# Small retention and sample products issued between the big products of the memory chunks

## Chip, cores and metric

The kernel runs on all 8 cores of one Trainium2 chip, each with its own share of the tokens. The metric is the device time of the slowest core, in microseconds (us).

## What is computed

The reference is one layer of a hybrid decoder for a prompt group (1024 tokens) and a sample group (8 sequences of 4 tokens) that share the weights. The mixer adds sliding-window attention and a gated retention; then come cross-attention over 256 memory tokens and a squared-ReLU MLP. What matters here is the retention, and the keys and values of the memory:

```python
def retention_chunk(state, q, k, v, log_g):
    ...
    inner = jnp.einsum('blhd,bshd->bhls', q, k) * decay[None]
    o = jnp.einsum('bhls,bshe->blhe', inner, v)
    ...
    o = o + jnp.einsum('blhd,bhde->blhe', q, state) * xi[None, :, :, None]
    ...
    new_state = jnp.exp(log_g * L)[None, :, None, None] * state + jnp.einsum('bshd,sh,bshe->bhde', k, zeta, v)
    return o, new_state

def memory_kv(mem, g_mem, w_xk, w_xv):
    mn = rms_norm(mem, g_mem)
    mk = (mn @ w_xk).reshape(B, N_MEM, N_X_HEADS, X_HEAD_DIM)
    mv = (mn @ w_xv).reshape(B, N_MEM, N_X_HEADS, X_HEAD_DIM)
```

The retention output is normalized per head (mean, variance), gated, and goes with the attention output through w_out. The sample group's window attention (4 tokens, 8 heads, so 32 rows of scores) is computed beside it.

## The kernel before

Each core has 128 prompt tokens and 4 sample tokens, T = 132 columns, with features on the partitions. The weights stream in as chunks of 1024 x 256 (1 MB), in the order of CHUNKS. Each chunk is split in two: ScalarE copies it to a rounded part (`hi`, tile whi, L499), VectorE subtracts that from the raw chunk (`lo`, tile wlo in bf16, L1156), and TensorE multiplies both. There are three split buffers and four raw ones; SP loads a chunk into a raw buffer once `lo` of the chunk four places before has freed it.

A memory chunk (`mem_keys`, L920, for mk0 to mk3; `mem_values`, L935, for mv0 to mv3) is 48 big products of the full 128 x 128 array by 256 columns: for each half m, 16 with whi (L927, L928) and then 8 with wlo (L932; `lo_there` waits for `lo`). It makes 256 output rows in a pair of PSUM banks, 0 and 1 or 2 and 3. The small products write banks 4 to 7.

All engines run an order that is written out by hand, and meet through semaphores. TensorE's order around the change is: own("g1"), the memory norm sum (`norm_sum`, L775: eight instructions with a matrix of ones), twelve transposes (L912 to L917, through `turn`, L720), mk0, the inner products of the retention (L959, L960), the sample's scores (L966, L967), mk1, the retention output (L975 to L978), the products for the new states (L983, L984), the transposes of the sample's probabilities, mk2, the mean sums over the retention output (L993), the sample's attention output (L1001, L1002), mk3, two transposes of the memory norm, the square sums of the retention output (L1014), mv0, mv1, mv2 and the w_out chunks. Every f32 product is two instructions. The shapes of the small ones, as weight rows x weight columns: L959 64 x 128, L960 64 x 4, L966 and L967 128 x 32, L975, L976, L978, L993 and L1014 128 x 128, L977 4 x 128, L983 128 x 64, L984 4 x 64, L1001 128 x 64, L1002 4 x 64.

ScalarE's order in this stretch: pieces of the attention output, the root of the memory norm (`root(1, ...)`, L522 and L523, behind the norm sum), hi(mk0), copies of the transposed values (semaphore turn2_kept), SiLU of g0 and g1 (L606), hi(mk1), hi(mk2), hi(mk3), the exponentials of the sample's scores, copies of the retention output, copies of the sample's transposed probabilities (s_pT), hi(mv0), the squares (L621), the sample's output (L623), hi(mv1), the roots of the retention norm.

VectorE's: lo(mk0), `invert(2, ...)` for the memory norm, the scaling of g1, krz and krs (L1335, L1336), lo(mk1), lo(mk2), the keeping of mk0, the decay of the inner products (L1342, L1344), the sample's maxima, lo(mk3), the keeping of mk1, the sample's probabilities, the new states, lo(mv0), the keeping of mk2, the centring (L1376), lo(mv1), the keeping of mk3, and `invert(4, ...)`, which begins with the reciprocal of L1167 on tile rdev. Behind it stand the rest of the retention norm, lo of the w_out chunks and the residual sums.

Of the kernel before, what the change touches and what calls it, by code (L numbers as in the profile page):

```python
# [26 lines left out]
P = 128  # L27
D = 1024
KB = D // P
SEQ = 1024  # L30
DT = 4
# [150 lines left out]
def layer(nc, io):  # L182
    with ExitStack() as ctx:
# [533 lines left out]
        def _(pe):  # L717
# [190 lines left out]

            pe.wait_ge(S("unit_evacuated"), EV["v1"])
            pe.wait_ge(S("norm_mean"), 2)  # L910
            for h in range(RH):
                turn(ps[:, 5, h * P:(h + 1) * P], zr[:, 4 + h, 0:P])  # L912
                mm = turn(ps[0:DT, 7, h * P:(h + 1) * P], zr[:, 4 + h, P:T])
            mm.then_inc(S("turn2"), 1)
            for j in range(2):
                turn(ps[:, 6, j * P:(j + 1) * P], zr[:, 2 + j, 0:P])
                mm = turn(ps[0:DT, 6, (2 + j) * P:(3 + j) * P], zr[:, 2 + j, P:T])  # L917
            mm.then_inc(S("turn2"), 1)

            def mem_keys(j):  # L920
# [12 lines left out]
                mm.then_inc(S("unit_done"), 1)  # L933

            def mem_values(j):  # L935
                name = f"mv{j}"
                begin(name, name)
                s, b = C[name] % N_SPLIT, bank_pair(name)
                for m in range(2):
                    c = slice(m * P, (m + 1) * P)  # L940
                    for k in range(KB):
                        pe.matmul(ps[:, b + m, 0:CW], mhi[:, k, c], whi[:, s, k, :], start=k == 0, stop=False)
                        pe.matmul(ps[:, b + m, 0:CW], mlo[:, k, c], whi[:, s, k, :], start=False, stop=False)
                    if m == 0:
# [4 lines left out]

            pe.wait_ge(S("mem_hi"), 1)  # L950
            pe.wait_ge(S("mem_lo"), 2)
            mem_keys(0)

            pe.wait_ge(S("state_made"), 1)
            pe.wait_ge(S("turn2_kept"), 2)
            for h in range(RH):
                r = slice(h % 2 * RQ, (h % 2 + 1) * RQ)
                j, b = h // 2, 4 + h % 2
                pe.matmul(ps[:, b, j * P:(j + 1) * P], zr[r, 2 + j, 0:P], zr[r, j, 0:P], start=True, stop=True)  # L959
                mm = pe.matmul(ps[0:DT, b, 2 * P + j * DT:2 * P + (j + 1) * DT], zr[r, 2 + j, P:T], zr[r, j, P:T], start=True, stop=True)  # L960
            mm.then_inc(S("ret_inner"), 1)

            pe.wait_ge(S("ret_kz"), 2)
            pe.wait_ge(S("qm_made"), 2)
            pe.wait_ge(S("cache_k_loaded"), 16)
            pe.matmul(ps[0:S32, 6, 0:WIN], qm[:], kcT[:], start=True, stop=True)  # L966
            pe.matmul(ps[0:S32, 6, WIN:WIN + DT], qm[:], kvcat[:, 0, 2 * P:], start=True, stop=True).then_inc(S("s_scores"), 1)  # L967
            mem_keys(1)

            pe.wait_ge(S("ret_decayed"), 4)  # L970
            pe.wait_ge(S("ret_q"), 3)
            pe.wait_ge(S("state_loaded"), 16)
            for h in range(RH):
                v = slice(h * RV, (h + 1) * RV)
                pe.matmul(ps[:, 5, h * P:(h + 1) * P], vrt[:, v], inner[:, h, :], start=True, stop=False)  # L975
                pe.matmul(ps[:, 5, h * P:(h + 1) * P], state[:, h // 2, :], rqx[:, h, 0:P], start=False, stop=True)  # L976
                pe.matmul(ps[:, 4, h * DT:(h + 1) * DT], vrs[:, v], inner_s[:, h, :], start=True, stop=False)  # L977
                mm = pe.matmul(ps[:, 4, h * DT:(h + 1) * DT], sst[:, h // 2, :], rqx[:, h, P:T], start=False, stop=True)  # L978
            mm.then_inc(S("ret_out"), 1)
            for h in range(RH):  # L980
                r = slice(h % 2 * RQ, (h % 2 + 1) * RQ)
                v = slice(h * RV, (h + 1) * RV)
                pe.matmul(ps[r, 7, h // 2 * RV:(h // 2 + 1) * RV], krz[:, h, :], vrt[:, v], start=True, stop=True)  # L983
                mm = pe.matmul(ps[r, 7, (2 + h // 2) * RV:(3 + h // 2) * RV], krs[:, h, :], vrs[:, v], start=True, stop=True)  # L984
            mm.then_inc(S("state_added"), 1)
            pe.wait_ge(S("s_probs"), 1)
            turn(ps[:, 6, 0:S32], ssc[:, 0:WIN])
            turn(ps[0:DT, 6, S32:2 * S32], ssc[:, WIN:]).then_inc(S("s_turned"), 1)
            mem_keys(2)

            pe.wait_ge(S("ret_kept"), 2)
            for i in range(2):
                mm = pe.matmul(ps[:, 4 + i, 0:2 * T], ones, ro[:, 2 * i:2 * i + 2, :].rearrange("p h t -> p (h t)"), start=True, stop=True)  # L993
            mm.then_inc(S("norm_summed"), 1)

            pe.wait_ge(S("s_pT"), 2)
            pe.wait_ge(S("cache_v_loaded"), 16)
            for kv in range(NKV):
                r = slice(kv * HD, (kv + 1) * HD)
                c = slice(kv * G * DT, (kv + 1) * G * DT)  # L1000
                pe.matmul(ps[r, 6, 0:G * DT], vc[:, r], psT[:, c], start=True, stop=False)  # L1001
                mm = pe.matmul(ps[r, 6, 0:G * DT], stok[:, 1, r], pnT[:, c], start=False, stop=True)  # L1002
            mm.then_inc(S("s_out"), 1)
            mem_keys(3)

            pe.wait_ge(S("s_kept"), 1)
            pe.wait_ge(S("norm_rstd"), 2)
            for a in range(2):
                mm = turn(ps[:, 6, a * P:(a + 1) * P], mem_rstd[:, a * P:(a + 1) * P])
            mm.then_inc(S("mem_rstd_turned"), 1)  # L1010

            pe.wait_ge(S("ret_squared"), 1)
            for i in range(2):
                mm = pe.matmul(ps[:, 4 + i, 0:2 * T], ones, rsq[:, 2 * i:2 * i + 2, :].rearrange("p h t -> p (h t)"), start=True, stop=True)  # L1014
# [609 lines left out]
```

## Time and profile before

| what | us |
|---|---|
| median of 3 runs (355.77 to 356.71) | 355.83 |
| the profiled execution | 356.58 |
| its span on the slowest core, core 2 | 354.8 |
| spans of all cores | 351.1 to 354.8 |
| busy time in that span: TensorE (PE) | 329.5 |
| VectorE (DVE) | 211.7 |
| ScalarE (ACT) | 158.0 |
| GpSimd (POOL) | 32.2 |

Times in the rows are microseconds from the start of core 2's span, if no other core is named. A row of a timeline merges like instructions that follow one another (x12): its second number runs from the first start to the last end. Ends of products on TensorE are modelled and include the time in the pipeline, so distances are best read from start to start. The idle time before a row stands in brackets, with what ended it. PEclk is the granted clock of TensorE: 1.00 is 2.4 GHz, 0.50 is 1.2 GHz.

### The profile page before, as it was taken

How to read it: one execution, taken by the hardware profiler on the slowest of the kernel's cores; microseconds unless marked ns; L12 is line 12 of the kernel's file. 1: busy time of each engine (PE TensorE's matmuls, PEld its weight loads, DVE VectorE, ACT ScalarE, POOL GpSimd, SP SyncE). 2: the span in 40 equal slices, each digit the busy share in tenths (PEclk: the TensorE clock that was granted, in tenths of full speed). 3: DMA queues.
4: the chain of work that ended last, by engine and by line, in shares of the span. 5: the costliest groups of instructions: out<-in, count | busy, mean ns of one | idle time of the engine just before them, and what ended most of it. 6: DMA issues, size and time to landing. Idle time of an engine off the chain costs nothing.

```text
span 354.8 us, 6370 instructions; the slowest of 8 cores (351.1 to 354.8 us)
## 1 busy us (share of the span) xinstructions
PE 329.5 (93%) x2726; PEld 303.9 (86%) x2726; DVE 211.7 (60%) x299; ACT 158.0 (45%) x230; POOL 32.2 (9%) x36
## 2 busy tenths in 40 slices
PE   7796999999998999999988899978799999999991
PEld 5686998899897897899988789978799999999990
DVE  1346387774195892279999996698999920000004
ACT  1455057473207543255487545779589720000001
POOL 0000000000920001000060000240000000111200
PEclk9699899999999986999999999999899999999998
DMA  6999449994307764340794658399999999992001
GB/s 100 335 334 329 179 116 310 290 344 172 118 17 200 274 229 157 120 125 11 261 307 163 259 197 257 126 292 324 342 345 339 347 336 345 346 314 103 2 2 61
DMA packets 13788, 78.30 MB, mean 221 GB/s; under 512 B 1784, under 2 KB 2304, under 8 KB 5824
## 3 DMA queue, kind: packets, MB, share of 16 engines
q1 hardware_dynamic: 13312, 77.21, 65.6%
q0 software_dynamic: 304, 0.66, 0.5%
q8 instruction: 22, 0.36, 0.5%
q10 hardware_dynamic: 144, 0.03, 0.1%
q14 instruction: 6, 0.05, 0.0%
HBM read 76.69 MB, written 1.33 MB: 220 GB/s over the span
## 4 chain that ended last, share of the span: by engine, by line
PE 73%; DVE 17%; ACT 3%; issue 3%; DMA 3%; POOL 1%; SPq 0%; DVEq 0%
PE ps L1142 16%; PE ps L741 14%; PE ps L751 7%; DVE wlo L1156 6%; PE ps L818 6%; PE ps L810 6%; PE ps L927 3%; DMA krg<-w_in 3%; PE ps L928 3%; PE ps L932 2%; DVE a_hl L1416 2%; PE ps L775 2%; PE ps L801 1%; PE ps L1060 1%; PE ps L1083 1%
## 5 line engine op out<-in xcount | busy, mean ns | idle before, releaser
L1156 DVE TENSOR_TENSOR wlo<-raw,whi 128x2048 bf16<-128x2048 f32 x34 | 77.5, 2285 | 11.9 <-ACT whi L499 11.7
L499 ACT ACTIVATE whi<-raw 128x2048 fp32r<-128x2048 f32 (+1 forms) x35 | 64.7, 1858 | 19.8 <-PE ps L751 10.1
L741 PE MATMUL ps<-a_hl,whi 128*128 128x264 f32 x448 | 64.0, 294 | 2.0 <-DVE tmp L1503 2.0
L741 PEld LDWEIGHTS ps<-a_hl,whi 128*128 128x128 f32 x448 | 57.7, 191 | 3.3 <-issue 2.7
L751 PE MATMUL ps<-a_bf,wlo 128*128 128x132 bf16 x448 | 32.3, 224 | 6.0 <-DVE wlo L1156 6.0
L1510 DVE TENSOR_TENSOR tmp<-ps,rstd 128x264 f32<-128x264 f32 x4 | 1.7, 433 | 54.2 <-PE ps L1142 54.2
L751 PEld LDWEIGHTS ps<-a_bf,wlo 128*128 128x128 bf16 x448 | 26.9, 99 | 8.2 <-DVE wlo L1156 4.5
L1142 PE MATMUL ps<-hid,raw 128*128 128x132 f32 x256 | 29.2, 276 | 0.0
L1142 PE MATMUL ps<-hid,raw_mlp 128*128 128x132 f32 x256 | 29.1, 276 | 0.0
L1142 PEld LDWEIGHTS ps<-hid,raw 128*128 128x128 f32 x256 | 29.0, 190 | 0.0
L1142 PEld LDWEIGHTS ps<-hid,raw_mlp 128*128 128x128 f32 x256 | 29.0, 190 | 0.0
L713 ACT ACTIVATE sq<-x 128x264 f32<-128x264 f32 x1 | 0.4, 423 | 56.9 <-DVE x L1512 56.9
L818 PE MATMUL ps<-pri_kw,pri_x 128*128 128x256 f32 x112 | 25.7, 382 | 0.0
L810 PE MATMUL ps<-krg,pri_xt 128*128 128x256 f32 x112 | 25.4, 381 | 0.0
L810 PEld LDWEIGHTS ps<-krg,pri_xt 128*128 128x128 f32 x112 | 20.9, 190 | 3.3 <-issue 0.3
L453 POOL TENSOR_TENSOR sq<-x 128x264 f32<-128x264 f32 x11 | 11.2, 1018 | 136.0 <-DVE x L1512 91.0
L818 PEld LDWEIGHTS ps<-pri_kw,pri_x 128*128 128x128 f32 x112 | 20.8, 190 | 2.6
L927 PE MATMUL ps<-mhi,whi 128*128 128x256 f32 x64 | 19.0, 326 | 0.4 <-ACT whi L499 0.4
L1156 DVE TENSOR_TENSOR wlo<-raw_mlp,whi 128x2048 bf16<-128x2048 f32 x8 | 18.3, 2290 | 1.2 <-ACT whi L499 1.1
L741 PE MATMUL ps<-b_hl,whi 128*128 128x264 f32 x128 | 17.7, 289 | 1.2 <-DVE x L1409 0.9
L928 PE MATMUL ps<-mlo,whi 128*128 128x256 f32 x64 | 18.2, 314 | 0.0
L741 PEld LDWEIGHTS ps<-b_hl,whi 128*128 128x128 f32 x128 | 16.1, 188 | 1.7 <-issue 1.6
(250 smaller groups left out, 502.3 us busy)
## 6 DMA issues: line engine op xcount, KB each, us to landing
raw<-w_up SPq DMA_DIRECT2D x8, 1024.0 KB, 10.7
raw_mlp<-w_up SPq DMA_DIRECT2D x8, 1024.0 KB, 14.3
raw<-w_dn SPq DMA_DIRECT2D x8, 1024.0 KB, 12.1
raw_mlp<-w_dn SPq DMA_DIRECT2D x8, 1024.0 KB, 11.2
raw<-w_in SPq DMA_DIRECT2D x5, 1024.0 KB, 15.2
raw<-w_mk SPq DMA_DIRECT2D x4, 1024.0 KB, 14.5
raw<-w_mv SPq DMA_DIRECT2D x4, 1024.0 KB, 6.4
raw<-w_out SPq DMA_DIRECT2D x4, 1024.0 KB, 6.3
```

What stands on the lines that cost most here:

```text
L453: pool.tensor_tensor(q, h, h, ALU.mult).then_inc(S("h_squared"), 1)
L499: return act.activation(out, in_, ACT.Copy, scale=scale)
L741: pe.matmul(ps[:, b + m, 0:w], whi[:, s, k, m * P:(m + 1) * P], hl[:, k0 + k].rearrange("p a t -> p (a t)"), start=first and k == 0, stop= ...
L751: mm = pe.matmul(ps[:, b + m, 0:w], wlo[:, s, k, m * P:(m + 1) * P], bf[:, k0 + k, :], start=False, stop=last and k == KB - 1, skip_group_ ...
L775: mm = pe.matmul(ps[:, bank, 0:w], ones, src[:, k, 0:w], start=i == 0, stop=i == len(blocks) - 1)
L810: mm = pe.matmul(ps[:, bank_pair(f"pk{n}"), 0:RH * RQ], pri_xt[n % 3][:, k, :], krg[:, k, :], start=k == 0, stop=k == KB - 1)
L818: mm = pe.matmul(ps[:, 4 + f // 2, f % 2 * 2 * P:(f % 2 + 1) * 2 * P], pri_x[n % 4][:, f * P:(f + 1) * P], pri_kw[n % 2][:], start=n == 0 ...
L927: pe.matmul(ps[:, b + m, 0:NM], w, mhi[:, k, :], start=k == 0, stop=False)
L928: pe.matmul(ps[:, b + m, 0:NM], w, mlo[:, k, :], start=False, stop=False)
L932: mm = pe.matmul(ps[:, b + m, 0:NM], wlo[:, s, k, m * P:(m + 1) * P], mbf[:, k, :], start=False, stop=k == KB - 1)
L1142: mm = pe.matmul(ps[:, b + i, 0:T], w[:, k, i * P:(i + 1) * P], hid[:, g * KB + k, :], start=g == 0 and k == 0, stop=g == 3 and k == KB - ...
L1156: dve.tensor_tensor(wlo[:, c % N_SPLIT], raw_of(c), whi[:, c % N_SPLIT].bitcast(F32), ALU.subtract).then_inc(S("w_lo"), 1)
```

## The change

The memory norm sum goes ahead of own("g1"). Each run of small products between two chunks becomes a generator, and mem_keys and mem_values take one step of it behind each of their big products, as long as there are steps. The transposes go into the first half of mk0, the inner products and the sample's scores into the first half of mk1, the retention output into the first half of mk2 and the state products and transposes of the probabilities into its second half, the mean sums into the first half of mk3 and the sample's output into its second, and the two transposes and the square sums into mv0. The products for the states are put in another order among themselves. On VectorE lo("mk2") moves behind the decays.

```diff
-            own("g1", a_hl, a_bf)
-
             pe.wait_ge(S("mem_squared"), 2)
             norm_sum(mem_sq, NM, range(KB // 2))
-
-            pe.wait_ge(S("unit_evacuated"), EV["v1"])
-            pe.wait_ge(S("norm_mean"), 2)
-            for h in range(RH):
-                turn(ps[:, 5, h * P:(h + 1) * P], zr[:, 4 + h, 0:P])
...
+            own("g1", a_hl, a_bf)
+
+
+            def turns():
+
+                pe.wait_ge(S("unit_evacuated"), EV["v1"])
+                pe.wait_ge(S("norm_mean"), 2)
+                for h in range(RH):
+                    turn(ps[:, 5, h * P:(h + 1) * P], zr[:, 4 + h, 0:P])
+                    yield
...
-            def mem_keys(j):
+            def mem_keys(j, *between):
+
                 name = f"mk{j}"
                 begin(name, name)
                 s, b = C[name] % N_SPLIT, bank_pair(name)
                 for m in range(2):
+                    steps = between[m]()
                     for k in range(KB):
                         w = whi[:, s, k, m * P:(m + 1) * P]
                         pe.matmul(ps[:, b + m, 0:NM], w, mhi[:, k, :], start=k == 0, stop=False)
+                        next(steps, None)
                         pe.matmul(ps[:, b + m, 0:NM], w, mlo[:, k, :], start=False, stop=False)
+                        next(steps, None)
                     if m == 0:
                         lo_there(name)
                     for k in range(KB):
                         mm = pe.matmul(ps[:, b + m, 0:NM], wlo[:, s, k, m * P:(m + 1) * P], mbf[:, k, :], start=False, stop=k == KB - 1)
-                mm.then_inc(S("unit_done"), 1)
...
+                        next(steps, None)
...
+            def inner_products():
+
+                pe.wait_ge(S("state_made"), 1)
+                pe.wait_ge(S("turn2_kept"), 2)
+                for h in range(RH):
+                    r = slice(h % 2 * RQ, (h % 2 + 1) * RQ)
+                    j, b = h // 2, 4 + h % 2
+                    pe.matmul(ps[:, b, j * P:(j + 1) * P], zr[r, 2 + j, 0:P], zr[r, j, 0:P], start=True, stop=True)
+                    yield
+                    mm = pe.matmul(ps[0:DT, b, 2 * P + j * DT:2 * P + (j + 1) * DT], zr[r, 2 + j, P:T], zr[r, j, P:T], start=True, stop=True)
...
+                    yield
...
+            def states_added():
+
+                for j in range(2):
+                    for k, v, c in ((krz, vrt, j), (krs, vrs, 2 + j)):
+                        for half in range(2):
+                            h, r = 2 * j + half, slice(half * RQ, (half + 1) * RQ)
+                            mm = pe.matmul(ps[r, 7, c * RV:(c + 1) * RV], k[:, h, :], v[:, h * RV:(h + 1) * RV], start=True, stop=True)
+                            if h == RH - 1 and c == 3:
+                                mm.then_inc(S("state_added"), 1)
+                            yield
+                pe.wait_ge(S("s_probs"), 1)
+                turn(ps[:, 6, 0:S32], ssc[:, 0:WIN])
+                yield
+                turn(ps[0:DT, 6, S32:2 * S32], ssc[:, WIN:]).then_inc(S("s_turned"), 1)
...
             pe.wait_ge(S("mem_hi"), 1)
             pe.wait_ge(S("mem_lo"), 2)
-            mem_keys(0)
...
+            mem_keys(0, turns, nothing)
+            mem_keys(1, inner_products, nothing)
+            mem_keys(2, retention_out, states_added)
+            mem_keys(3, retention_mean, sample_out)
+            mem_values(0, retention_squares)
             mem_values(1)
             mem_values(2)
...
             lo("mk1")
-            lo("mk2")
             kept("mk0", mkT[:, 0:2, :])
             dve.wait_ge(S("ret_inner"), 1)
...
+            lo("mk2")
             dve.wait_ge(S("s_scores"), 1)
```

The generators that are left out here (retention_out, retention_mean, sample_out, retention_squares) hold the same products and waits as before, with a yield behind each product.

## Rows read from the trace of the kernel before

**Rows 1.** The chain of waits of core 2, in order of time: start us, us, what.

```profile
154.21 0.91 PE ps L1014 x4
...
156.40 3.46 DVE rdev L1167
...
197.05 2.22 PE ps L1060 x8
```

**Rows 2.** Stretches of core 2: us, each engine's busy us, granted clock (PEclk), DMA share, GB/s.

```profile
122.70:124.00 1.30, 1.30 (x6) 1.30 (x7) 1.30 (x1) 1.30 (x1) 0.00 (x0) 0.56 0.00 0
...
126.00:127.00 1.00, 1.00 (x10) 0.82 (x10) 1.00 (x1) 0.98 (x2) 0.00 (x0) 0.87 0.00 0
...
136.00:138.40 2.40, 2.40 (x11) 1.15 (x10) 0.15 (x1) 0.00 (x0) 0.00 (x0) 0.60 0.46 195
...
142.00:143.50 1.50, 1.50 (x11) 1.10 (x9) 0.94 (x1) 0.00 (x0) 0.00 (x0) 0.56 0.00 0
```

**Rows 3.** TensorE (PE) in time order: start us, us, instruction, count [idle before].

```profile
112.28 1.50 PE L720 MATMUL ps<-tab,zr 128*128 128x128 f32 x12 [1.02 <-ACT sq L523]
...
114.19 0.36 PE L927 MATMUL ps<-mhi,whi 128*128 128x256 f32 x1 [0.41 <-ACT whi L499]
```

**Rows 4.** ScalarE (ACT) in time order, around the memory norm's root and hi(mk1).

```profile
111.30 0.47 ACT L522 ACTIVATE mem_rstd<-ps,small 128x256 f32<-128x256 f32 x1 [1.88 <-PE ps L775]
...
120.75 5.49 ACT L499 ACTIVATE whi<-raw 128x2048 fp32r<-128x2048 f32 x3
```

**Rows 5.** TensorE in time order: the inner products and s_scores, up to mk1.

```profile
120.08 0.49 PE L959 MATMUL ps<-zr 64*128 64x128 f32 x2
120.49 0.19 PE L960 MATMUL ps<-zr 64*4 64x4 f32 x2
120.61 0.48 PE L959 MATMUL ps<-zr 64*128 64x128 f32 x2
...
122.22 0.41 PE L966 MATMUL ps<-kcT,qm 128*32 128x128 f32 x2
...
122.70 0.47 PE L927 MATMUL ps<-mhi,whi 128*128 128x256 f32 x1
```

**Rows 6.** TensorE in time order: the first product of mv1 and the first of mv2.

```profile
160.39 0.36 PE L942 MATMUL ps<-whi,mhi 128*128 128x256 f32 x1
...
165.91 0.36 PE L942 MATMUL ps<-whi,mhi 128*128 128x256 f32 x1
```

**Rows 7.** TensorE in time order: the first products of states_added and of mk2.

```profile
134.57 0.43 PE L983 MATMUL ps<-vrt,krz 128*64 128x128 f32 x2
134.94 0.43 PE L984 MATMUL ps<-vrs,krs 4*64 4x128 f32 x2
...
138.44 0.58 PE L927 MATMUL ps<-mhi,whi 128*128 128x256 f32 x1
```

**Rows 8.** TensorE in time order: the last sample product and the start of mk3.

```profile
147.97 0.28 PE L1002 MATMUL ps<-pnT,stok 4*64 4x16 f32 x2
148.18 0.39 PE L927 MATMUL ps<-mhi,whi 128*128 128x256 f32 x1
148.40 0.28 PE L928 MATMUL ps<-mlo,whi 128*128 128x256 f32 x1
```

**Rows 9.** TensorE's weight loads (PEld) in time order: the first of the inner products.

```profile
120.08 0.29 PEld L959 LDWEIGHTS ps<-zr 64*128 64x128 f32 x2 [0.21 <-issue]
```

**Rows 10.** TensorE in time order: the first head of retention_out.

```profile
129.88 0.39 PE L975 MATMUL ps<-inner,vrt 128*128 128x128 f32 x2
130.11 0.39 PE L976 MATMUL ps<-rqx,state 128*128 128x128 f32 x2
130.42 0.38 PE L977 MATMUL ps<-inner_s,vrs 4*128 4x4 f32 x2
130.73 0.39 PE L978 MATMUL ps<-rqx,sst 128*128 128x4 f32 x2
```

**Rows 11.** A stretch of core 7, columns as in rows 2.

```profile
122.70:126.10 3.40, 3.23 (x29) 2.95 (x28) 3.40 (x2) 3.38 (x3) 0.00 (x0) 1.00 0.00 0
```

More of the change, by code:

```diff
@@ L938, in mem_values @@
                 s, b = C[name] % N_SPLIT, bank_pair(name)
+                steps = between()
                 for m in range(2):
@@ L942, in mem_values @@
                         pe.matmul(ps[:, b + m, 0:CW], mhi[:, k, c], whi[:, s, k, :], start=k == 0, stop=False)
+                        next(steps, None)
                         pe.matmul(ps[:, b + m, 0:CW], mlo[:, k, c], whi[:, s, k, :], start=False, stop=False)
+                        next(steps, None)
                     if m == 0:
@@ L948, in mem_values, with nothing @@
                 mm.then_inc(S("unit_done"), 1)
+            def nothing():
+                yield
[6 more added lines that the diff above has]
+                    pe.matmul(ps[:, b, j * P:(j + 1) * P], zr[r, 2 + j, 0:P], zr[r, j, 0:P], start=True, stop=True)
+                    yield
+                    mm = pe.matmul(ps[0:DT, b, 2 * P + j * DT:2 * P + (j + 1) * DT], zr[r, 2 + j, P:T], zr[r, j, P:T], start=True, stop=True)
+                    if h == RH - 1:
+                        mm.then_inc(S("ret_inner"), 1)
+                    yield
+                pe.wait_ge(S("ret_kz"), 2)
+                pe.wait_ge(S("qm_made"), 2)
+                pe.wait_ge(S("cache_k_loaded"), 16)
+                pe.matmul(ps[0:S32, 6, 0:WIN], qm[:], kcT[:], start=True, stop=True)
+                yield
+                pe.matmul(ps[0:S32, 6, WIN:WIN + DT], qm[:], kvcat[:, 0, 2 * P:], start=True, stop=True).then_inc(S("s_scores"), 1)
@@ new lines, in retention_out @@
+            def retention_out():
+                pe.wait_ge(S("ret_decayed"), 4)
+                pe.wait_ge(S("ret_q"), 3)
+                pe.wait_ge(S("state_loaded"), 16)
+                for h in range(RH):
+                    v = slice(h * RV, (h + 1) * RV)
+                    pe.matmul(ps[:, 5, h * P:(h + 1) * P], vrt[:, v], inner[:, h, :], start=True, stop=False)
+                    yield
+                    pe.matmul(ps[:, 5, h * P:(h + 1) * P], state[:, h // 2, :], rqx[:, h, 0:P], start=False, stop=True)
+                    yield
+                    pe.matmul(ps[:, 4, h * DT:(h + 1) * DT], vrs[:, v], inner_s[:, h, :], start=True, stop=False)
+                    yield
+                    mm = pe.matmul(ps[:, 4, h * DT:(h + 1) * DT], sst[:, h // 2, :], rqx[:, h, P:T], start=False, stop=True)
+                    if h == RH - 1:
+                        mm.then_inc(S("ret_out"), 1)
+                    yield
@@ new lines, in retention_mean, with sample_out @@
+            def retention_mean():
+                yield
+                pe.wait_ge(S("ret_kept"), 2)
+                for i in range(2):
+                    mm = pe.matmul(ps[:, 4 + i, 0:2 * T], ones, ro[:, 2 * i:2 * i + 2, :].rearrange("p h t -> p (h t)"), start=True, stop=True)
+                    if i == 0:
+                        yield
+                mm.then_inc(S("norm_summed"), 1)
+            def sample_out():
+                pe.wait_ge(S("s_pT"), 2)
+                pe.wait_ge(S("cache_v_loaded"), 16)
+                for kv in range(NKV):
+                    r = slice(kv * HD, (kv + 1) * HD)
+                    c = slice(kv * G * DT, (kv + 1) * G * DT)
+                    pe.matmul(ps[r, 6, 0:G * DT], vc[:, r], psT[:, c], start=True, stop=False)
+                    yield
+                    mm = pe.matmul(ps[r, 6, 0:G * DT], stok[:, 1, r], pnT[:, c], start=False, stop=True)
+                    if kv == NKV - 1:
+                        mm.then_inc(S("s_out"), 1)
+                    yield
@@ new lines, in retention_squares @@
+            def retention_squares():
+                pe.wait_ge(S("s_kept"), 1)
+                pe.wait_ge(S("norm_rstd"), 2)
+                for a in range(2):
+                    mm = turn(ps[:, 6, a * P:(a + 1) * P], mem_rstd[:, a * P:(a + 1) * P])
+                    if a == 1:
+                        mm.then_inc(S("mem_rstd_turned"), 1)
+                    yield
+                pe.wait_ge(S("ret_squared"), 1)
+                for i in range(2):
+                    mm = pe.matmul(ps[:, 4 + i, 0:2 * T], ones, rsq[:, 2 * i:2 * i + 2, :].rearrange("p h t -> p (h t)"), start=True, stop=True)
+                    if i == 0:
+                        yield
+                mm.then_inc(S("norm_summed"), 1)
@@ L950, in _ @@
             pe.wait_ge(S("mem_hi"), 1)
             pe.wait_ge(S("mem_lo"), 2)
-            mem_keys(0)
[L954 to L1014, printed above, removed]
-            mm.then_inc(S("norm_summed"), 1)
-            mem_values(0)
+            mem_keys(0, turns, nothing)
+            mem_keys(1, inner_products, nothing)
+            mem_keys(2, retention_out, states_added)
+            mem_keys(3, retention_mean, sample_out)
```

20 lines of the change are left out of this document (13 added, 7 removed).

## Prediction

> **What bounds the kernel now.** I read the chain of waits first, then TensorE's rows in time order, then the granted clock of short stretches, and last the rows of the products that the change moves. The chain from 114 to 155 us is TensorE, one chunk after another, until the four L1014 products that sum the squares of the retention output. From there it goes to the reciprocal of L1167 on VectorE and does not leave VectorE for long until the first cross scores, L1060, 40.65 us behind that reciprocal [rows 1]; on all eight cores this distance is 40.6 to 40.7 us. So whatever moves the reciprocal moves the end by as much, and the change is worth what it does to TensorE between mk0 and L1014.
>
> Two things are slow in that stretch. The clock falls from its full level, 2.4 GHz, to 1.2 GHz twice, each time behind a run of small products: it is at half inside 122.70 to 127.0, and again from within 136.0 to 138.4 until within 142.0 to 143.5 [rows 2]. From the shares in these rows the half-speed stretches last about 3.4 and 6.8 us. TensorE was not idle before either fall. And mk0 starts late: ScalarE waits 1.88 us for the memory norm sum, and TensorE stands 1.02 us and then 0.41 us [rows 3, 4].
>
> **The change, part by part.** *Norm sum ahead of g1.* The eight products are the same and POOL has squared the memory long before. They now end before ScalarE comes to its root, so the 1.88 us of waiting goes [rows 4]. g1 ends later by the length of the sum, but VectorE reads it only behind lo(mk0) and the inversion: nothing. mk0 starts at 114.19 - 1.88 = 112.3.
>
> *What is late next.* ScalarE's hi(mk1) stands behind the SiLU of g1, that behind VectorE's inversion and lo(mk0), and these behind hi(mk0). None of these is touched, so this chain moves by 1.88 us and no more. It ended with hi(mk1): three copies from 120.75 in 5.49 us put its end at 122.58, just ahead of mk1's first product at 122.70 [rows 4, 5]. Now mk1 can't start before 120.8.
>
> *mk0 with the twelve transposes.* A chunk by itself takes 5.52 us [rows 6]. The transposes run at 0.11 us each (twelve, 1.50 us with the last one's end [rows 3]), inside or outside: mk0 ends at 112.3 + 5.5 + 1.3 = 119.1. TensorE then stands 1.7 us until 120.8. The inner products used to fill that hole; now they are behind it, in mk1.
>
> *What a small product costs between big ones.* This decides. In its own run an L959 pair takes 0.41 us, an L960 pair 0.12, the four s_scores instructions 0.48 [rows 5], an L983 or L984 pair 0.36 [rows 7], an L1002 pair 0.21 [rows 8]. These use 64 or 4 of the array's rows, or 64 or 32 of its columns. Ahead of the first of them the weight load stands idle for 0.21 us [rows 9]: it waits until the big product has left the array. The same happens going back: the first big product behind L1002 takes 0.22 us to the next [rows 8] instead of 0.12 (5.52 us for 48 [rows 6]), its own load being exposed. A big product alone between two such small ones thus takes about 0.22 and 0.09 to leave, 0.31 instead of 0.12: **0.19 us more for each small product of another shape**. Products of the full 128 x 128 shape (the transposes, L975, L976, L993, L1014) pay nothing.
>
> The Trainium skill, TensorE: Matmul & The Clock Gate, "Step-by-step: what each phase is for", says that TensorE pulls a weight load ahead of running products, which would hide these loads; by it alone the sum would be the faster rival below. Its page TensorEngine Tiling (Array Packing), "Key Properties", says that changing the tiling mode drains the array; the idle load ahead of L959 is on this page's side [rows 9].
>
> *Sums of the stages at full clock.* Inner products with s_scores: 4 x (0.41 + 0.12) + 0.48 + 10 x 0.19 = 4.5, with a last exit 4.6 us, against 2.6 in one run. mk1 ends at 120.8 + 5.5 + 4.6 = 130.9. retention_out: of its four pairs a head only L977 (4 rows, 0.31 us [rows 10]) pays 0.19, and the full pairs cost 0.22 each: 4 x 1.16 = 4.7, as in its own run (129.88 to 134.57 [rows 7, 10]). states_added: 8 x (0.36 + 0.19) = 4.4, and the two transposes of ssc about 0.35 each, 5.1 in all against 3.3 at full clock. mk2 ends at 130.9 + 5.5 + 4.7 + 5.1 = 146.2. mk3: 5.5 + 0.9 (L993) + 4 x (0.21 + 0.19) = 8.0, to 154.2. In mv0, four big products, two transposes and L1014: 0.5 + 0.2 + 0.9, to 155.8. From the end of L1014 to the reciprocal it was 156.40 - 155.12 = 1.28 [rows 1]: 157.1. VectorE's lo(mv1), ahead of the reciprocal, waits through ScalarE for the sample products, which end late in mk3; I allow 0.2 more. **At full clock +0.9 us**: the clock's recovery (some 4 us) and the 1.9 us at mk0 are eaten by 28 prices of 0.19 and the hole ahead of mk1.
>
> *The clock.* At the fall by 122.8, 2.6 us of inner products had run; at the one in 136.0 to 138.4, about 2 us of L983 and L984 behind retention_out, through which it held. Now the inner products with ten lone big ones take 4.6 + 1.2 = 5.8 us behind a 1.7 us hole, and states_added takes 6.3 us; in each the array streams full products for about a fifth of the time. So I expect a fall in both, 2 to 3 us in. The remaining 3.3 to 4 us then take about 1.75 times as long (bounds 1 and 2: streams double, waits do less) and lose 2.5 to 3 us; and the clock came back only after 3.5 to 4.8 us of big products at half speed (122.70 to 126.3; 138.4 to 143.3 [rows 2, 5, 7]), which lose 1.7 to 2.4. That is 4.2 to 5.4 us a fall, 9.5 for both. The sum is 0.9 + 9.5 = +10.4 us, less some 0.2 because cores fall at different points and the slowest core of before already had the most half-speed time: **+10.2**. The profiled execution took 356.58 us (span 354.8); its 366.8 stands 0.75 above the median of the runs, 355.83, so I say 366.0.
>
> *The rest.* lo(mk2) goes behind the decays on VectorE: it waits for the inner products in mk1 and ends some 5 us before mk2's low products ask for it; the raw slot that it frees is for mv2, wanted much later, and SP's queue behind it (out0 on) waits for later slots anyway. hi(mv0) and lo(mv0) move behind s_turned late in mk2, covered by mk3. Every small product has a place: at most 16 of the 24 places of a half are used, so nothing is left out.
>
> **The rivals.** *Faster: the small products keep the price of their own runs, and big ones between them hold the clock.* Then mk1 ends at 120.8 + 5.5 + 2.6 = 128.9, mk2 at 142.4, mk3 at 149.7, the reciprocal at 152.6: -3.8, **352.0**. For it: the falls follow unbroken runs of small products. Against: the idle load [rows 9], which no semaphore explains: L976 takes 0.31 us up to L977, where nothing is waited for, against 0.23 for L975 up to L976 [rows 10]. It decides once the price of a small product between big ones is below some 0.15.
>
> *Level: the price is paid, but the clock never falls.* +0.9, **356.7**. For it: core 7 kept full clock through and behind its inner products [rows 11], as did five of the eight cores. Against: all eight fell behind L983 and L984. The Trainium skill, TensorE: Matmul & The Clock Gate, "Why this matters for your kernels", asks only that idle gaps between bursts be short; by that rule the clock would stay, but the trace shows falls with TensorE busy.
>
> *Half: one fall.* mk1 holds its clock and states_added does not, or the other way: +0.9 + 4.8, **361.5**.
>
> **How the numbers follow.** Forecast 0.67; one fall 0.13; level 0.08; faster 0.10; something slower still 0.02. The predicted time is the forecast's, 366.0. Its own range is 363.5 to 368.5 (4.2 to 5.4 a fall, and the phase of the slowest core). To hold eight in ten the range goes down into the one-fall case: 359.0 to 368.5. A measurement of this kernel can tell about 0.3%, 1.1 us. Slower 0.82, same 0.08, faster 0.10.
>
> **What would show it.** Right: mk0 near 112.3; TensorE idle 1.5 us or more ahead of mk1, released by ScalarE's copy; weight loads idle ("issue") ahead of each L959, L983, L1001 product and big products behind them 0.2 us or more apart; half clock in both mk1 and mk2; L1014 about 10 us later and the 40.65 us behind it unchanged. Wrong: full clock through mk1 and mk2, or a big product behind a small one starting 0.12 us later; or mk1 starting before 120.

## The result, and the profile after

The changed kernel takes **364.69 us** (median of four runs, 364.47 to 366.6) against 355.8 for the kernel before beside it: the ratio is **1.0261, 95% interval 1.0219 to 1.0304**, slower. The profiled execution also took 364.69 us; its slowest core is core 1, with a span of 362.8 us (core 2 and 354.8 before). Medians here are over all executions of a kernel, ratios over those alone in which no half of the chip's cores showed a lower clock than the other.

Line numbers moved: L927, L928 and L932 are now L937, L939 and L944; L959 and L960 are L978 and L980; L977 is L1002; L983 and L984 are L1015; L1001 and L1002 are L1041 and L1043; L1014 is L1059, L1060 is L1114, and the reciprocal of `rdev` L1221.

TensorE of core 1 in time order, at the starts of the chunks and in the first products of mk1 (start us, us, instruction, count, idle before):

```profile
112.28 0.36 PE L937 MATMUL ps<-mhi,whi 128*128 128x256 f32 x1 [1.01 <-ACT whi L499]
...
112.70 0.27 PE L720 MATMUL ps<-tab,zr 128*4 128x128 f32 x1
...
120.79 0.38 PE L937 MATMUL ps<-mhi,whi 128*128 128x256 f32 x1 [1.38 <-ACT whi L499]
121.10 0.48 PE L978 MATMUL ps<-zr 64*128 64x128 f32 x2
121.52 0.39 PE L939 MATMUL ps<-mlo,whi 128*128 128x256 f32 x1
121.83 0.19 PE L980 MATMUL ps<-zr 64*4 64x4 f32 x2
121.95 0.39 PE L937 MATMUL ps<-mhi,whi 128*128 128x256 f32 x1
...
135.14 0.36 PE L937 MATMUL ps<-mhi,whi 128*128 128x256 f32 x1
135.34 0.38 PE L998 MATMUL ps<-inner,vrt 128*128 128x128 f32 x2
135.48 0.36 PE L939 MATMUL ps<-mlo,whi 128*128 128x256 f32 x1
...
142.82 0.43 PE L1015 MATMUL ps<-vrt,krz 128*64 128x128 f32 x2
...
146.88 0.68 PE L1015 MATMUL ps<-vrs,krs 4*64 4x128 f32 x2
...
153.06 0.56 PE L937 MATMUL ps<-mhi,whi 128*128 128x256 f32 x1
...
161.46 0.37 PE L958 MATMUL ps<-whi,mhi 128*128 128x256 f32 x1
```

mk0 starts at 112.28 instead of 114.19 [rows 3], mk1 at 120.79 instead of 122.70 [rows 5]. From there on time is lost. A big product ahead of an L978 or L980 product holds TensorE for 0.31 us (120.79 to 121.10, 121.52 to 121.83). Ahead of L998, which has the full 128 x 128 shape, it holds it for 0.20 (135.14 to 135.34), and the L998 pair then only 0.14: the two together take their own times, 0.12 and 0.22. The transposes with weights of 128 rows and 4 columns (L720, the row at 112.70) belong on this side too: the big product ahead of one holds TensorE for 0.20 (112.50 to 112.70), the transpose for 0.03. mk1 took 14.35 us, mk2 17.92, mk3 8.40.

Three groups of weight loads (PEld) of core 1 (count, busy us, mean ns, idle us before them):

```profile
L939 PEld LDWEIGHTS ps<-mlo,whi 128*128 128x128 f32 x41 | 9.7, 236 | 2.1 <-issue 1.7
...
L978 PEld LDWEIGHTS ps<-zr 64*128 64x128 f32 x8 | 1.6, 247 | 0.7 <-issue 0.4
...
L998 PEld LDWEIGHTS ps<-inner,vrt 128*128 128x128 f32 x8 | 1.2, 190 | 0.0
```

The loads of L978 stand idle, those of the full-shaped L998 don't. The loads of L939, big products many of which stand behind a product of another shape, stand idle too. For most of this time no semaphore is behind it (issue).

Stretches of core 1 (us, busy us of each engine, granted clock, DMA share, GB/s):

```profile
119.60:123.00 3.40, 2.21 (x10) 1.42 (x11) 2.23 (x2) 3.40 (x3) 0.00 (x0) 0.99 0.81 325
123.00:133.20 10.20, 10.20 (x42) 7.38 (x42) 6.76 (x13) 3.21 (x5) 0.00 (x0) 0.50 0.40 133
133.20:146.90 13.70, 13.70 (x95) 10.98 (x94) 1.28 (x5) 0.67 (x2) 0.00 (x0) 1.00 0.35 132
146.90:153.70 6.80, 6.80 (x27) 4.82 (x27) 2.59 (x5) 2.06 (x3) 1.13 (x2) 0.50 0.11 39
153.70:163.00 9.30, 9.30 (x70) 8.19 (x69) 3.50 (x5) 4.24 (x6) 0.00 (x0) 1.00 0.33 115
```

The clock is at half for 17 us of this part, against some 3.4 + 6.8 before [rows 2]. The first stretch, 10.2 us, is the same length on all eight cores; the second is 6.8 us on four cores, 10.2 on one and 3.4 on three. The first begins 1.9 us behind the first L978, the second 4.0 us behind the first L1015; over all cores it is 0.5 to 2.1 and 3.3 to 6.5 us.

VectorE and ScalarE of core 1, and the end of the chain of waits (start us, us, what):

```profile
109.41 0.46 ACT L522 ACTIVATE mem_rstd<-ps,small 128x256 f32<-128x256 f32 x1
...
118.84 5.50 ACT L499 ACTIVATE whi<-raw 128x2048 fp32r<-128x2048 f32 x3
...
159.23 0.18 ACT L499 ACTIVATE zmix<-ps 128x16 f32<-128x16 f32 x1 [2.75 <-PE ps L1043]
```

```profile
161.60 2.29 DVE L1210 TENSOR_TENSOR wlo<-raw,whi 128x2048 bf16<-128x2048 f32 x1 [5.80 <-ACT whi L499]
...
164.69 3.45 DVE L1221 RECIPROCAL rdev<-rdev 128x528 f32<-128x528 f32 x1
```

```profile
164.60 0.18 DVE b_hl L1215
164.78 3.37 DVE rdev L1221
...
205.32 0.70 PE ps L1114 x2
```

The root of the memory norm no longer waits (1.88 us before [rows 4]), and hi(mk1) begins 1.91 us earlier. From the reciprocal to L1114 it is 40.63 us (40.65 [rows 1]). On this core the chain reaches the reciprocal through VectorE's queue: lo(mv1) waits for ScalarE, and that for the last sample products in mk3 (159.23).

### The profile page after: what moved, and what is told of

Its sections match the earlier page's. It is cut to its first block, busy times and chain, and to the rows that moved or that the text cites. A ratio compares the mean times of both kernels' runs of the same rounds, so it can differ in the third digit from the quotient of the medians.

```text
span 362.8 us, 6370 instructions; the slowest of 8 cores (358.5 to 362.8 us)
## 1 busy us (share of the span) xinstructions
PE 336.5 (93%) x2726; PEld 306.8 (85%) x2726; DVE 211.5 (58%) x299; ACT 158.4 (44%) x230; POOL 32.2 (9%) x36
## 4 chain that ended last, share of the span: by engine, by line
PE 69%; DVE 19%; ACT 4%; issue 3%; DMA 3%; POOL 1%; SPq 0%; DVEq 0%; ACTq 0%
PE ps L1196 16%; PE ps L741 14%; DVE wlo L1210 7%; PE ps L751 6%; PE ps L818 6%; PE ps L810 6%; PE ps L939 3%; PE ps L937 3%; DMA krg<-w_in 3%; ACT whi L499 2%; DVE a_hl L1470 2%; PE ps L944 2%; PE ps L801 1%; PE ps L1114 1%; PE ps L1137 1%
## 5 line engine op out<-in xcount | busy, mean ns | idle before, releaser
L741 PEld LDWEIGHTS ps<-a_hl,whi 128*128 128x128 f32 x448 | 58.5, 194 | 3.1 <-issue 2.5
L751 PE MATMUL ps<-a_bf,wlo 128*128 128x132 bf16 x448 | 31.4, 221 | 6.1 <-DVE wlo L1210 6.1
L937 PE MATMUL ps<-mhi,whi 128*128 128x256 f32 x64 | 22.6, 368 | 2.4 <-ACT whi L499 2.4
L453 POOL TENSOR_TENSOR sq<-x 128x264 f32<-128x264 f32 x11 | 11.2, 1018 | 134.5 <-DVE x L1566 90.9
L939 PE MATMUL ps<-mlo,whi 128*128 128x256 f32 x64 | 21.9, 359 | 0.0
L937 PEld LDWEIGHTS ps<-mhi,whi 128*128 128x128 f32 x64 | 14.0, 218 | 4.2 <-issue 2.0
## 6 DMA issues: line engine op xcount, KB each, us to landing
raw<-w_up SPq DMA_DIRECT2D x8, 1024.0 KB, 10.2
```

The costliest lines, as they stand in the source:

```text
L453: pool.tensor_tensor(q, h, h, ALU.mult).then_inc(S("h_squared"), 1)
L741: pe.matmul(ps[:, b + m, 0:w], whi[:, s, k, m * P:(m + 1) * P], hl[:, k0 + k].rearrange("p a t -> p (a t)"), start=first and k == 0, stop= ...
L751: mm = pe.matmul(ps[:, b + m, 0:w], wlo[:, s, k, m * P:(m + 1) * P], bf[:, k0 + k, :], start=False, stop=last and k == KB - 1, skip_group_ ...
```

## The experiments

Ten kernels. Each ratio is to the kernel before on the same chip.

| kernel | median us | ratio (95% interval) |
|---|---|---|
| e1: before, norm sum ahead of g1 | 354.73 | 0.9949 (0.9927 to 0.9970) |
| e2: changed, small products of full shape | 353.81 | 0.9912 (0.9877 to 0.9946) |
| e3: changed, inner products in a run | 357.77 | 1.0033 (1.0010 to 1.0056) |
| e4: changed, states in a run | 359.83 | 1.0094 (1.0071 to 1.0117) |
| e5: changed, wait ahead of mk1 filled | 363.34 | 1.0183 (1.0144 to 1.0222) |
| e6: changed, all other shapes in runs | 353.01 | 0.9900 (0.9876 to 0.9924) |
| e7: as e6, runs grouped by shape | 349.40 | 0.9790 (0.9767 to 0.9814) |
| e8: as e7, full shapes of retention_out in mk2 | 349.28 | 0.9802 (0.9776 to 0.9827) |
| e9: as e1, runs grouped by shape | 349.10 | 0.9787 (0.9767 to 0.9807) |
| e10: as e7, lo(mk2) where it was | 349.15 | 0.9795 (0.9775 to 0.9816) |

**e1, the norm sum alone.**

```diff
-            own("g1", a_hl, a_bf)
-
             pe.wait_ge(S("mem_squared"), 2)
             norm_sum(mem_sq, NM, range(KB // 2))
+            own("g1", a_hl, a_bf)
```

> The kernel before, with only the memory norm sum moved ahead of g1; all small products stay in their runs. Theory (the sum of the prediction: the move takes ScalarE's root out of the chain, mk0 starts 1.88 us earlier, mk1 starts no earlier than ScalarE's copy at 120.8 lets it): mk0 starts near 112.3, mk1 near 120.8 to 121.0, 354.0 us (353.5 to 354.6), 0.5% faster than before. Rival (ScalarE's queue of copies sets the later chunks whatever mk0 does): 355.8, no difference.

0.9949, some 1.8 us less: that half of the change is a gain, of the size that the forecast gave it. Stretches of core 2 and of core 5, columns as above:

```profile
112.00:152.00 40.00, 39.79 (x312) 34.86 (x312) 26.85 (x39) 20.19 (x28) 2.00 (x3) 1.00 0.67 214
...
112.00:152.00 40.00, 39.98 (x266) 33.90 (x264) 21.38 (x37) 16.18 (x24) 1.99 (x3) 0.83 0.47 155
```

Core 2 keeps its clock for the whole part, core 5 has the lowest mean, and the other six lie between, at 0.87 to 0.91. So the fall is still there on seven cores; it only isn't new. And the rest of the change, from 0.9949 to 1.0261, costs 3.1%, 11 us.

**e2, the same places, the full shape.** Ten products are edited in this way:

```diff
-                    pe.matmul(ps[:, b, j * P:(j + 1) * P], zr[r, 2 + j, 0:P], zr[r, j, 0:P], start=True, stop=True)
+                    pe.matmul(ps[:, b, j * P:(j + 1) * P], zr[:, 2 + j, 0:P], zr[:, j, 0:P], start=True, stop=True)
...
-                    pe.matmul(ps[:, 4, h * DT:(h + 1) * DT], vrs[:, v], inner_s[:, h, :], start=True, stop=False)
+                    pe.matmul(ps[:, 4, h * DT:(h + 1) * DT], vrt[:, v], inner[:, h, 0:DT], start=True, stop=False)
```

> The changed kernel, with the inner products, sample scores, the sample part of retention_out, the states, the two transposes of the sample scores and the sample products fed with 128x128 operands: as many instructions in the same places with as many columns, but they compute other numbers (the retention and sample outputs are not those of the reference). Theory (each product of another shape between big ones costs 0.19 us more, and the thin stretches that it makes bring the clock down): a small product and the big one after it stand 0.11 to 0.13 us apart, not 0.31; no half-speed stretch of 10.2 us on every core; 28 x 0.19 = 5.3 us less and some of the clock, 353 to 358 us. Rival (it is the alternation itself, a small product between big ones, whatever its shape): stays at 363 to 365 us with 0.31 us apart. Third possibility (price by shape, the clock falls anyway): 359 to 360.

TensorE of core 1 in time order, and two stretches of it:

```profile
117.58 0.39 PE L937 MATMUL ps<-mhi,whi 128*128 128x256 f32 x1 [1.38 <-ACT whi L499]
117.80 0.38 PE L978 MATMUL ps<-zr 128*128 128x128 f32 x2
117.94 0.37 PE L939 MATMUL ps<-mlo,whi 128*128 128x256 f32 x1
118.14 0.28 PE L980 MATMUL ps<-zr 128*128 128x4 f32 x2
118.29 0.36 PE L937 MATMUL ps<-mhi,whi 128*128 128x256 f32 x1
```

```profile
117.60:125.40 7.80, 7.80 (x69) 7.56 (x69) 7.60 (x13) 5.40 (x6) 0.00 (x0) 1.00 0.41 139
125.40:136.60 11.20, 11.20 (x102) 11.00 (x100) 3.68 (x9) 2.04 (x5) 0.55 (x1) 1.00 0.53 186
```

This tells the two theories apart. The instructions stand in the same order between the same big products, the wait ahead of mk1 is still 1.38 us, and more of the array is used, yet mk1 takes 7.8 us instead of 14.35 and mk2 11.2 instead of 17.92. A big and a small product together take 0.35 us, the sum of their own times (the distances are 0.22 and 0.14, not 0.12 as the expectation put it), and the weight loads of L939 no longer stand idle (0.0 us). Seven of the eight cores keep full clock; core 0 alone has 6.8 us at half, and it is the slowest. So alternating as such costs nothing beyond the products' own times, and the price hangs on the shape.

**e3 and e4, one group back in its run.**

```diff
-            mem_keys(1, inner_products, nothing)
+            for _ in inner_products():
+                pass
+            mem_keys(1, nothing, nothing)
```

> The changed kernel, with the inner products and the sample scores put back in one run between mk0 and mk1. Theory (price by shape: inner products and scores cost 4.6 us between big products and 2.6 in a run, and a run would lie partly in the 1.4 us in which TensorE waits ahead of mk1): mk1 starts near 122.0, without products of another shape in it, 3.4 us less at full clock and part of the first half-speed stretch: 357.5 to 361.5 us, 359.5 at best guess. Rival (what is late is ScalarE's and VectorE's queue, or the clock falls just the same): 363 to 365.

357.77, in the theory's range: 2.3% of 356 less than the changed kernel, some 8 us. mk1 now starts at 121.95 on core 6, and on all cores the stretch from the run to the end of mk1 is at full clock; a first fall comes only in mk2. The rows are core 6's mk1 and mk2, and its clock ahead of mk2 and in the fall:

```profile
121.95 0.38 PE L937 MATMUL ps<-mhi,whi 128*128 128x256 f32 x1
...
127.54 0.36 PE L937 MATMUL ps<-mhi,whi 128*128 128x256 f32 x1
```

```profile
122.00:127.50 5.50, 5.50 (x48) 5.27 (x48) 5.40 (x11) 3.71 (x3) 0.00 (x0) 1.00 0.57 197
...
138.60:148.80 10.20, 10.20 (x36) 7.25 (x36) 4.13 (x7) 2.07 (x3) 1.14 (x2) 0.50 0.13 32
```

e4 does the same with the states (in `mem_keys`, for mk2 alone):

```diff
                     steps = between[m]()
+                    if j == 2 and m == 1:
+                        for _ in steps:
+                            pass
```

> The changed kernel, with the states and the two transposes of the sample scores in one run between the two halves of mk2; the retention outputs stay between the big products of its first half. Theory (price by shape): 5.1 us between big products against 3.3 in a run, 1.8 us less, and up to 2 us of the second half-speed stretch: 361 to 363.5 us. Rival (only the inner products in mk1, where the first stretch at half speed lies, make the kernel slower): 364 to 365.

359.83, faster than the theory's range, by 1.7% of 356 or 6 us against the changed kernel. The run was cheaper than the old one, because the changed order puts two heads of one shape side by side (core 4):

```profile
142.92 0.44 PE L1018 MATMUL ps<-vrt,krz 128*64 128x128 f32 x4
143.29 0.43 PE L1018 MATMUL ps<-vrs,krs 4*64 4x128 f32 x4
```

Four instructions take 0.37 us; in the old order two took that [rows 7]. And no second fall is left on any core: core 4 is at 1.00 from 133.0 to 147.4. The first, in mk1, stays at 6.8 to 10.2 us.

**e5, the wait ahead of mk1 filled.**

```diff
             mem_keys(0, turns, nothing)
+            pe.wait_ge(S("state_made"), 1)
+            for _ in range(12):
+                pe.matmul(ps[:, 4, 0:NM], mhi[:, 0, 0:P], mhi[:, 0, :], start=True, stop=True)
             mem_keys(1, inner_products, nothing)
```

> The changed kernel, with 12 more products of full shape (mhi by mhi, into a bank that is written anew afterwards) between mk0 and mk1, where TensorE waits 1.4 us. Theory (the clock falls from the products of another shape in mk1, not from the wait ahead of it): the half-speed stretch near 121 to 133 stays on every core; 364.7 us (363.5 to 366). Rival (the wait ahead of mk1 brings the clock down): the first half-speed stretch is gone, about 5 us less, 359 to 361.

Neither side has it all. Core 6, TensorE and stretches:

```profile
118.66 1.67 PE L1069 MATMUL ps<-mhi 128*128 128x256 f32 x12
120.29 0.38 PE L937 MATMUL ps<-mhi,whi 128*128 128x256 f32 x1
120.61 0.48 PE L978 MATMUL ps<-zr 64*128 64x128 f32 x2
```

```profile
120.30:125.20 4.90, 4.90 (x26) 3.19 (x25) 3.00 (x3) 4.82 (x3) 0.00 (x0) 1.00 0.36 89
125.20:132.00 6.80, 6.80 (x31) 5.58 (x31) 6.07 (x11) 0.59 (x3) 0.00 (x0) 0.50 0.62 226
```

With TensorE busy right up to mk1 the fall still comes on every core, so the wait isn't its cause. But it comes 4.6 us behind the first L978 here (3.8 to 5.3 over the cores), against 0.5 to 2.1 in the changed kernel and 0.6 to 3.6 in e4, whose mk1 and whose wait are the same, and it lasts 3.4 to 6.8 us instead of 10.2 (6.8 to 10.2 in e4). The ratio goes from 1.0261 to 1.0183, their intervals just touching: 2.8 us by the ratios, 1.35 by the medians, which stand beside different executions of the kernel before. So the wait brings the fall forward.

**e6 and e7, all other shapes in runs, then grouped.** e6:

```diff
-            mem_keys(1, inner_products, nothing)
-            mem_keys(2, retention_out, states_added)
-            mem_keys(3, retention_mean, sample_out)
+            for _ in inner_products():
+                pass
+            mem_keys(1, nothing, nothing)
+            for steps in (retention_out(), states_added()):
+                for _ in steps:
+                    pass
+            mem_keys(2, nothing, nothing)
+            mem_keys(3, retention_mean, nothing, sample_out)
```

(`sample_out` runs as a whole ahead of mk3's second half.)

> The changed kernel, with everything that holds products of another shape back in runs: inner products and scores ahead of mk1, retention outputs and states ahead of mk2, sample products between the halves of mk3. What stays between big products is of full shape or a transposition (the turns in mk0, the retention sums in mk3 and mv0, the transposes of mem_rstd), and the norm sum stays ahead of g1. Theory (full shapes cost only their own time between big products, the loss is in the other shapes): as the kernel with the norm sum moved alone, which gave 0.995 of before: 353.5 to 355.5 us. Rival (part of the loss lies in the alternation of full shapes, or in the order of VectorE's queue, which stays as changed): 357 to 360.

353.01: the loss is gone, and the result is a little under the expected range; the states' paired order came along. e7 sorts each run by shape (inner products shown; the four L977 products go ahead of the full-shaped ones, the four `krz` products ahead of the four `krs`):

```diff
                     pe.matmul(ps[:, b, j * P:(j + 1) * P], zr[r, 2 + j, 0:P], zr[r, j, 0:P], start=True, stop=True)
                     yield
+                for h in range(RH):
+                    r = slice(h % 2 * RQ, (h % 2 + 1) * RQ)
+                    j, b = h // 2, 4 + h % 2
                     mm = pe.matmul(ps[0:DT, b, 2 * P + j * DT:2 * P + (j + 1) * DT], zr[r, 2 + j, P:T], zr[r, j, P:T], start=True, stop=True)
```

> As the kernel with all products of another shape in runs, and inside each run products of one shape stand together: four of 64 rows, then four of 64 rows with 4 columns; the four retention outputs of 4 rows ahead of the twelve of full shape; the four states of 128 rows ahead of the four of 4 rows. Theory (each change of shape costs about 0.09 us of drain and a weight load that is not covered, so inner products, retention outputs and states get 0.5 to 1 us shorter each; the first of these is partly hidden by the wait ahead of mk1): 1 to 3 us less than with the runs in the old order, 351 to 354 us, 0.985 to 0.995 of before. Rival (the price hangs on each product's own operands, not on the change between shapes): the same as with the runs in the old order, within 0.5 us.

349.40, under the expected 351 to 354. TensorE of core 0, and its clock from mk0 to the reciprocal:

```profile
118.94 0.71 PE L981 MATMUL ps<-zr 64*128 64x128 f32 x8
119.58 0.25 PE L986 MATMUL ps<-zr 64*4 64x4 f32 x8
119.76 0.41 PE L993 MATMUL ps<-kcT,qm 128*32 128x128 f32 x2
...
126.47 1.05 PE L1004 MATMUL ps<-inner_s,vrs 4*128 4x4 f32 x8
127.45 0.49 PE L1008 MATMUL ps<-inner,vrt 128*128 128x128 f32 x2
...
130.22 0.66 PE L1024 MATMUL ps<-vrt,krz 128*64 128x128 f32 x8
130.81 0.65 PE L1024 MATMUL ps<-vrs,krs 4*64 4x128 f32 x8
131.39 0.27 PE L720 MATMUL ps<-tab,ssc 32*128 32x32 f32 x2
```

```profile
111.90:147.80 35.90, 35.55 (x309) 32.63 (x310) 24.80 (x38) 18.68 (x27) 1.36 (x3) 1.00 0.63 213
```

The sixteen inner instructions take 0.82 us instead of 2.14 [rows 5], retention_out 3.75 instead of 4.69 [rows 7, 10], the states 1.17. And the clock stays at 1.00 on all eight cores, where e6 still fell on five. The first is worth some 2 us where both keep their clock (from mk0 to the reciprocal 37.83 on e6's core 1, 35.95 on the cores of e7); the rest of the 3.6 us between the medians is the clock. It counts behind the changed part too: on most cores of every kernel the clock falls once more between 238 and 260 us. In e7 the way from the reciprocal to the end takes 196.5 us on the three cores without that fall, 198.1 where it lasts 3.4 us and 199.2 to 199.5 where it lasts 6.8. The slowest cores of the kernel before and of the changed kernel both have 3.4 us of it, so it doesn't bear on their difference; why its length differs stays open.

**e8, e9 and e10, what of the change is left.** e8 puts the twelve full-shaped products of retention_out between mk2's big ones:

```diff
-            for steps in (retention_out(), states_added()):
-                for _ in steps:
-                    pass
-            mem_keys(2, nothing, nothing)
+            for _ in retention_samples():
+                pass
+            mem_keys(2, retention_out, nothing, states_added)
```

e9 is e1 with its runs grouped in the same way, and nothing between big products (states shown):

```diff
                 pe.matmul(ps[r, 7, h // 2 * RV:(h // 2 + 1) * RV], krz[:, h, :], vrt[:, v], start=True, stop=True)
+            for h in range(RH):
+                r = slice(h % 2 * RQ, (h % 2 + 1) * RQ)
+                v = slice(h * RV, (h + 1) * RV)
                 mm = pe.matmul(ps[r, 7, (2 + h // 2) * RV:(3 + h // 2) * RV], krs[:, h, :], vrs[:, v], start=True, stop=True)
```

e10 is e7 with `lo("mk2")` in its old place:

```diff
             lo("mk1")
+            lo("mk2")
             kept("mk0", mkT[:, 0:2, :])
...
-            lo("mk2")
             dve.wait_ge(S("s_scores"), 1)
```

> As the grouped runs, but the twelve retention outputs of full shape stand between the big products of mk2's first half (the four of 4 rows in a run ahead of mk2, the states in a run between its halves). Theory (full shapes cost nothing extra between big products and keep the other runs apart, so the clock falls on fewer cores): 0.3 to 3 us less than the grouped runs, 350 to 353.5 us. Rival (in a run of one shape they cost their own time already, and the clock falls as before): within 0.5 us of the grouped runs.

> The kernel before, with the norm sum ahead of g1 and the products of one shape together inside their runs; nothing stands between big products. Theory (the gain of the grouped runs, 0.979 of before, comes from fewer changes of shape and from the clock that then stays up; the full-shape products between big ones add only what they no longer pay at the head of a run, under 1 us): 349.5 to 351.5 us, 0.980 to 0.986 of before, and no stretch at half speed in this part on nearly all cores. Rival (the full-shape products between the big ones carry the gain): 353 to 355 us, as with the norm sum moved alone.

> The grouped runs, with VectorE's remainder of mk2's weights back ahead of mk0's evacuation, where it was before the change. Theory (that move is worth nothing, as the forecast had it): the same as the grouped runs within 1 us, 348.5 to 350.4 us. Rival (the order of VectorE's queue matters now that TensorE is faster: the decays and with them the retention outputs come later): 1 to 3 us more, 350.5 to 352.5.

All four grouped kernels lie between 0.9787 and 0.9802, inside one another's intervals. For e8 the rival holds: full shapes cost the same between big products as in a run. e9 fell a little under its range and shows that what stays interleaved in e7 brings nothing measurable. TensorE's idle time ahead of mk1 is 0.18 us in e7's core 0 and 1.16 in e9's, but mk1 starts when ScalarE is done in both (8.5 us behind mk0's start). e10 says the same of lo(mk2). The clock fell on one core of e9 (mean 0.95) and on none of e8 and e10. The simplest of the four is thus the kernel before with the norm sum moved and its runs sorted by shape (e9): **2.1% faster than before** (1.9 to 2.3), and 4.6% faster than the changed kernel.

## Why the prediction was right, and where a term was off

The forecast was the likeliest case at 366.0, and 364.69 came. Its steps, on core 1:

| step | forecast | measured |
|---|---|---|
| mk0 starts | 112.3 | 112.28 |
| mk1 starts | 120.8 | 120.79 |
| big product ahead of another shape | 0.31 | 0.31 |
| mk1 ends (130.9 and a fall of 4.2 to 5.4) | 135.1 to 136.3 | 135.14 |
| mk2 (15.3 and a fall of 4.2 to 5.4) | 19.5 to 20.7 | 17.92 |
| mk3 | 8.0 | 8.40 |
| from mv0 to the reciprocal (with the 0.2 allowed for lo(mv1)) | 3.1 | 3.23 |
| from the reciprocal to the cross scores | 40.65 | 40.63 |

*The norm sum* was worth what the forecast said, by itself (e1) and in mk0's start. That the two starts of mk0 and mk1 agree to 0.02 us is luck: the forecast was made on core 2, and core 1 is the slowest now. Over the eight cores mk0 starts at 111.2 to 114.2 us before and at 109.5 to 112.3 in the changed kernel, 2.0 us earlier in the mean. What does not hang on the core is the distance from mk0 to mk1, 8.5 us on all eight, as forecast.

*What is late next.* hi(mk1) bounded mk1, and TensorE stood 1.38 us ahead of it, released by ScalarE's copy; the forecast had 1.7, and 1.5 as its least.

*The price of another shape* was right to 0.02 us (0.29 to 0.32 ahead of every such product of core 1 at full clock), and e2 shows that it is the shape. The Trainium skill, TensorEngine Tiling (Array Packing), "Key Properties", says that changing the tiling mode drains the array; the trace agrees, with 0.31 us ahead of a product with 64 rows against 0.20 ahead of a full-shaped one. The rival that took its price from the runs (*Faster*) is ruled out by the same rows.

*The term that was mis-sized is the second fall.* The forecast let each fall come "2 to 3 us in" and cost 4.2 to 5.4 us. In mk1 it came 1.9 us in and mk1 ended where the forecast had it. In mk2 it came 4.0 us behind the first L1015, with two of the eight states left, and cost 17.92 - 15.3 = 2.6 us, with some 0.4 more in mk3, where it ended. The other cores show that its size goes with its length at half speed: from mk2's start to mv0's, against the 23.3 us of the sum (15.3 + 8.0), it cost 1.7 us on the three cores where it lasted 3.4 us, 2.9 to 3.0 on the four where it lasted 6.8, and 4.6 on core 6, where it lasted 10.2; the later it came, the shorter it was. e5 points to what makes the delays differ: without the wait ahead of it the fall in mk1 comes 4.6 us in as well. The forecast named the 1.7 us hole ahead of the inner products, but gave both falls one delay.

It also read that delay in the kernel before from core 2, and said that all eight cores fell behind L983 and L984. On cores 5 and 6 the clock fell ahead of them, within retention_out, and stayed at half for 10.2 us. Core 5, whose first L983 starts at 130.93, with columns as in rows 2:

```profile
129.50:132.90 3.40, 3.40 (x15) 2.15 (x14) 0.43 (x2) 0.67 (x2) 0.00 (x0) 0.52 0.76 193
```

At the reciprocal the sum comes to 156.4 + 10.2 = 166.6, and 164.69 was measured: mk1 0.5 less than the middle of its range, mk2 2.1 less, mk3 0.4 and the way to the reciprocal 0.1 more, and 0.2 that the forecast had taken off for the differences between cores. The medians differ by less, 1.3 us, since the forecast had taken off 0.75 us for a profiled run that was slower than its median, and this one wasn't. The square sums came 8.1 us later (162.12 for the first L1059, 154.05 for L1014), not the 10 that the forecast named as a sign.

*The clock without a cause.* *Level* and *Half* are ruled out by two stretches at half speed on every core. The Trainium skill, TensorE: Matmul & The Clock Gate, "Why this matters for your kernels", asks for short idle gaps. The trace shows that this was not enough here: filling the gap of 1.38 us in e5 shortened the first stretch from 10.2 us to between 3.4 and 6.8, but did not prevent it, and TensorE's rows show no idle time at all ahead of the second. What shape and order of products make the clock fall is narrowed by e2 and e7 and not settled: in this part, no fall on seven of eight cores where every product has the full shape, and one fall on the 32 cores of the four kernels with grouped runs.

What the forecast didn't look for is the way out. It read that an L983 pair takes 0.36 us in its run, but not that the run paid the price of a change of shape at every product too.

## What to carry to other kernels

Before small products are put between big ones, compare the array shape (rows and columns of the weights) of both: those of the full shape cost only their own time here, and each of another shape made a big product 0.19 us longer. The transposes with 128 x 4 weights are an exception, at no extra cost, so read the price from a few rows before you count. A run of small products is not slow because it is a run, but because shapes alternate inside it; sort it by shape first. If the clock falls in such a part, look at which products ran ahead of the fall, not only at the idle time.

## What was not expected of the hardware

- Neighbours of one shape that use different halves of the array took little more time than one of them: a `krz` product with two instructions took 0.37 us alone [rows 7], two heads on the two column halves 0.37 together (e4), four 0.59 (e7). Four L981 products on alternating row halves took 0.64, where one took 0.41 [rows 5]. The Trainium skill, TensorE: Matmul & The Clock Gate, "Why this matters for your kernels", says that small products on distinct row or column groups run concurrently; these rows fit that, and the four L1004 products of e7, which all use the same rows, took 0.98. No run separates it from what is saved by loading smaller weights and by no longer changing shape.
- Using more of the array was faster than using less: with full-shaped operands mk1 and mk2 took 19.0 us together on core 1 (e2), with the small ones 32.3, two falls of the clock included.
- TensorE stayed busy by the rows through both falls, 10.20 of 10.20 and 6.80 of 6.80 us in those stretches; as the ends of products are modelled, standstills as short as those of the weight loads would not show there.
